# FFN up-projection: high and low token parts as one moving operand of 512 columns

**Profile.** The page is one execution under the profiler, slowest core; times in us unless marked ns, Lnnn a source line. Parts: engine busy times, 40 slices in busy tenths (PEclk is TensorE's granted clock), DMA queues, the critical chain, the costliest instruction groups (busy, mean ns, idle before and its releaser), DMA issues.

```text
span 850.6 us, 16138 instructions
## 1 busy us (share of the span) xinstructions
PE 828.7 (97%) x6634; PEld 676.5 (80%) x6634; DVE 489.5 (58%) x842; ACT 378.4 (44%) x572; POOL 58.3 (7%) x93
## 2 busy tenths in 40 slices
PE   6999999999999999999999999999999999999996
PEld 6999998999999988998898999999855555555552
DVE  4455667766766778666763445486753333333335
ACT  4555664455445556376453544554421111111123
POOL 0210031000000000200110000000110000000010
PEclk9999999999999999999999999999999999999999
DMA  9864462565556562544333332559989999999991
GB/s 288 278 216 133 137 178 86 194 198 165 181 196 197 174 220 78 173 149 149 100 101 100 100 101 71 178 196 412 359 332 409 409 409 409 409 408 409 409 375 52
DMA packets 102482, 194.35 MB, mean 228 GB/s; under 512 B 4669, under 2 KB 70560, under 8 KB 102288
## 3 DMA queue, kind: packets, MB, share of 16 engines
q1 hardware_dynamic: 99664, 185.61, 60.8%
q0 software_dynamic: 2176, 5.66, 2.0%
q10 hardware_dynamic: 576, 2.14, 0.7%
HBM read 192.34 MB, written 1.05 MB: 227 GB/s over the span
## 4 chain that ended last, share of the span: by engine, by line
PE 87%; DVE 6%; ACT 3%; issue 2%; DMA 1%; DVEq 0%; ACTq 0%
PE PG L2025 14%; PE PG L2617 14%; PE PG L2027 13%; PE PG L2026 13%; PE PG L2639 7%; PE PM L2648 4%; PE PM L2025 2%; PE PM L2027 2%; PE PM L2026 2%; ACT whi L836 2%; PE PG L2626 1%; PE PM L2470 1%; DVE wlo L1345 1%; PE PG L2085 1%; PE PM L2101 1%
## 5 line engine op out<-in xcount | busy, mean ns | idle before, releaser
L2025 PE MATMUL PG<-hT_hi,whi 128*128 128x256 f32 (+1 forms) x816 | 235.5, 289 | 0.1
L2027 PE MATMUL PG<-hT_hi,wlo 128*128 128x256 f32 (+1 forms) x816 | 230.5, 282 | 0.0
L2026 PE MATMUL PG<-hT_lo,whi 128*128 128x256 f32 (+1 forms) x816 | 230.3, 282 | 0.0
L1345 DVE TENSOR_TENSOR wlo<-raw,whi 128x2048 fp32r<-128x2048 f32 x74 | 169.5, 2291 | 72.3 <-ACT whi L836 72.1
L2025 PEld LDWEIGHTS PG<-hT_hi,whi 128*128 128x128 f32 x816 | 153.8, 189 | 6.3 <-issue 3.0
L2027 PEld LDWEIGHTS PG<-hT_hi,wlo 128*128 128x128 f32 x816 | 154.1, 189 | 0.0
L2026 PEld LDWEIGHTS PG<-hT_lo,whi 128*128 128x128 f32 x816 | 153.6, 188 | 0.2
L836 ACT ACTIVATE whi<-raw 128x2048 fp32r<-128x2048 f32 x74 | 141.3, 1910 | 24.7 <-PE PG L2027 22.3
L2617 PE MATMUL PG<-expert_w,xw 128*64 128x256 f32 x992 | 113.9, 382 | 0.0
L2617 PEld LDWEIGHTS PG<-expert_w,xw 128*64 128x64 f32 x992 | 68.6, 137 | 36.4 <-issue 5.2
L1936 DVE SCALAR_TENSOR_TENSOR y_lo<-PG,small,y_hi 128x512 fp32r<-128x512 f32 x31 | 23.3, 750 | 125.5 <-ACT y_hi L1264 125.5
(11 more groups left out here) (519 smaller groups left out, 1323.8 us busy)
## 6 DMA issues: line engine op xcount, KB each, us to landing
expert_w<-in_expert_w_gate SPq DMA_DIRECT2D x64, 512.0 KB, 15.4
expert_w<-in_expert_w_up SPq DMA_DIRECT2D x64, 512.0 KB, 15.8
expert_w<-in_expert_w_down SPq DMA_DIRECT2D x32, 1024.0 KB, 16.9
raw<-in_ffn_w_up SPq DMA_DIRECT2D x22, 1024.0 KB, 5.1
raw<-in_w_in SPq DMA_DIRECT2D x22, 1024.0 KB, 5.2
raw<-in_moba_w_qkv SPq DMA_DIRECT2D x12, 1024.0 KB, 5.9
raw<-in_ffn_w_down SPq DMA_DIRECT2D x11, 1024.0 KB, 4.9
raw<-in_moba_w_o SPq DMA_DIRECT2D x4, 1024.0 KB, 5.1
```

Source lines behind the costliest of these rows:

```text
L1345: dve.tensor_tensor(lo_of(n), raw[:, n % R, :], hi_of(n).bitcast(F32), ALU.subtract).then_inc(s_lo, 1)
L2025: pe.matmul(dst, lh, rh, start=start, stop=False, **kw)
L2026: pe.matmul(dst, lh, rl, start=False, stop=False, **kw)
L2027: return pe.matmul(dst, ll, rh, start=False, stop=stop, **kw)
```

**Timings so far.**

| what | value |
|---|---|
| time, median of 3 runs | 852.75 us (852.39 to 852.83) |
| time of the profiled execution | 852.38 us, span 850.6 us |
| PE busy, whole span | 828.7 us, 97% |
| ACT, DVE busy, whole span | 378.4 us (44%), 489.5 us (58%) |
| stretch 172 to 204 us (FFN), 32 us | PE 32.00, PEld 29.63, DVE 22.97, ACT 15.89 us busy |
| waits of PE in 152 to 307 us | longest 0.4 us, for `wlo` |
| ACT `y_hi<-PG`, 128x512 out of PSUM | 688 ns mean |
| DVE `y_lo<-PG,small,y_hi`, 128x512 out of PSUM | 750 ns mean |
| TensorE clock granted | 1.00 in every FFN stretch |

**Reference program.**

```python
def _conv_ffn(x, w_up, conv_w, conv_b, w_down):
    u = _causal_dwconv(x @ w_up, conv_w, conv_b)
    gate, up = jnp.split(u, 2, axis=-1)
    return (jax.nn.silu(gate) * up) @ w_down
```

**Patch.** The two parts of the tokens become two halves of one tensor, `hT`. One matmul with the high weights takes both halves (512 columns) and fills a whole bank; the product with the low weights (256 columns) adds to the bank's first half. ScalarE copies the second halves of two banks to SBUF, VectorE adds the first halves; taps and bias then work from SBUF. The order of work on ScalarE and VectorE within a step is changed as well. The last step's up features stay in the old form.

```diff
-        hT_hi = place("hT_hi", [P, KD, NT], 29440, F32R)
-        hT_lo = place("hT_lo", [P, KD, NT], 38144, F32R)
+        hT = place("hT", [P, 2, KD, NT], 29440, F32R)
+        hT_hi, hT_lo = hT[:, 0, :, :], hT[:, 1, :, :]
...
# ScalarE
-            def affine(j, dst, bank, tile0, s_done, par, cnt, gran):
+            def affine(dst, src, tile0, s_done, par, s_src, count):
+                act.wait_ge(s_src, count)
+                for f in range(2):
+                    act.activation(dst[:, par, f, :], src[:, f, :], ACT.Identity,
+                                   scale=col(2 * 2 * FT + tile0 + f), bias=col(3 * 2 * FT + tile0 + f)).then_inc(s_done, 1)
+
+            def low_product(dst, bank, s_done, gran):
                 act.wait_ge(s_gran, gran)
-                for f in range(2):
-                    act.activation(dst[:, par, f, :], PG[:, bank + f, 0:SEQ], ACT.Identity,
-                                   scale=col(2 * 2 * FT + tile0 + f), bias=col(3 * 2 * FT + tile0 + f)).then_inc(s_done, 1)
+                act.activation(dst[:, :, :], PG[:, bank:bank + 2, SEQ:2 * SEQ], ACT.Copy).then_inc(s_done, 1)
 
             def ffn_step(n, j, par, it, first=False, last=False):
 
-                affine(j, cgate, 0, 2 * j, s_gaff, par, None, n + 1 + 6 * it)
+                low_product(gate_pre, 0, s_gaff, n + 1 + 6 * it)
                 hi_part(n + 2, it)
-                act.wait_ge(s_gconv, j + 1)
+                affine(cgate, gate_pre, 2 * j, s_gaff, par, s_gsum, j + 1)
+                act.wait_ge(s_gtap, 3 * j + 3)
                 act.activation(cgate[:, par, :, :], cgate[:, par, :, :], ACT.Silu).then_inc(s_gsilu, 1)
+                if not last:
+                    low_product(up_pre, 2, s_uaff, n + 2 + 6 * it)
+                hi_part(n + 3, it)
                 if last:
-                    hi_part(n + 3, it)
-                affine(j, cup, 2, FT + 2 * j, s_uaff, par, None, n + 2 + 6 * it)
-                if not last:
-                    hi_part(n + 3, it)
+                    affine(cup, PG[:, 2:4, 0:SEQ], FT + 2 * j, s_uaff, par, s_gran, n + 2)
                 else:
+                    affine(cup, up_pre, FT + 2 * j, s_uaff, par, s_usum, j + 1)
+                if not first:
                     hi_part(n + 4, it)
                 act.wait_ge(s_hid, j + 1)
                 act.activation(hid_hi[:, par, :, :], hid[:, par, :, :], ACT.Copy).then_inc(s_hidhi, 1)
-                if not first and not last:
-                    hi_part(n + 4, it)
...
# VectorE
+            def both_parts(dst, bank, s_sum, s_aff, j):
+
+                dve.wait_ge(s_aff, 3 * j + 1)
+                dve.tensor_tensor(dst[:, :, :], PG[:, bank:bank + 2, 0:SEQ], dst[:, :, :], ALU.add).then_inc(s_sum, 1)
...
             def ffn_step(n, j, par, it, first=False, last=False):
-                taps(cgate, par, 0, 2 * j, s_gaff, s_gtap, s_gconv, j)
+                both_parts(gate_pre, 0, s_gsum, s_gaff, j)
                 lo_part(n + 2, it)
+                taps(cgate, gate_pre, par, 2 * j, s_gaff, s_gtap, j, 3 * j + 2)
                 if last:
                     lo_part(n + 3, it)
-                taps(cup, par, 2, FT + 2 * j, s_uaff, s_utap, s_uconv, j)
-                if not last:
+                    taps(cup, PG[:, 2:4, 0:SEQ], par, FT + 2 * j, s_uaff, s_utap, j, 3 * j + 1)
+                else:
+                    both_parts(up_pre, 2, s_usum, s_uaff, j)
                     lo_part(n + 3, it)
+                    taps(cup, up_pre, par, FT + 2 * j, s_uaff, s_utap, j, 3 * j + 2)
                 dve.wait_ge(s_gsilu, j + 1)
-                dve.wait_ge(s_uconv, j + 1)
+                dve.wait_ge(s_utap, 3 * j + 3)
                 dve.tensor_tensor(hid[:, par, :, :], cgate[:, par, :, :], cup[:, par, :, :], ALU.mult).then_inc(s_hid, 1)
+                if not first and not last:
+                    lo_part(n + 4, it)
                 dve.wait_ge(s_hidhi, j + 1)
                 dve.tensor_tensor(hid_lo[:, par, :, :], hid[:, par, :, :], hid_hi[:, par, :, :].bitcast(F32), ALU.subtract).then_inc(s_hidlo, 1)
-                if not first:
+                if last:
                     lo_part(n + 4, it)
...
# TensorE
+            def split2(bank, lh, ll, r, start, stop):
+
+                pe.matmul(bank, lh, r, start=start, stop=False, skip_group_check=True)
+                return pe.matmul(bank[:, 0:SEQ], ll, r[:, 0, :], start=False, stop=stop, skip_group_check=True)
...
+            def features_wide(n, bank, it=0, halves=None):
+
+                pe.wait_ge(s_lo, n + 1 + 6 * it)
+                hw, lw = w_of(n)
+                for f in range(2):
+                    for k in range(KD):
...
+                        mm = split2(PG[:, bank + f, :], hw[:, k, P * f:P * f + P], lw[:, k, P * f:P * f + P], hT[:, :, k, 0:SEQ], k == 0, k == KD - 1)
+                mm.then_inc(s_gran, 1)
...
                 if not first:
-                    pe.wait_ge(s_gconv, j)
+                    pe.wait_ge(s_gsum, j)
...
-                features(n, 0, hT_hi, hT_lo, slice(0, SEQ), it, halves=(s_xlo, 7, 8) if first else None)
+                features_wide(n, 0, it, halves=(s_xlo, 7, 8) if first else None)
                 if not first:
-                    pe.wait_ge(s_uconv, j)
-                features(n + 1, 2, hT_hi, hT_lo, slice(0, SEQ), it)
+                    pe.wait_ge(s_usum, j)
+                if last:
+                    features(n + 1, 2, hT_hi, hT_lo, slice(0, SEQ))
+                else:
+                    features_wide(n + 1, 2, it)
```

More of the change, by code:

```diff
@@ L140, in build @@
         MT = place("MT", [META, D], PH + 92160)
+        gate_pre = place("gate_pre", [P, 2, SEQ], PH + 98304)
+        up_pre = place("up_pre", [P, 2, SEQ], PH + 98304 + 2048)
         ln_cols_rows = place("ln_cols_rows", [2 * KD, P], PH + 97280)
@@ L173, in build @@
         s_colsT, s_cols = sem("s_colsT"), sem("s_cols")
-        s_gaff, s_gtap, s_gconv, s_gsilu, s_uaff, s_utap, s_uconv, s_hid, s_hidhi, s_hidlo = (
-            sem(n) for n in ("s_gaff", "s_gtap", "s_gconv", "s_gsilu", "s_uaff", "s_utap", "s_uconv", "s_hid", "s_hidhi", "s_hidlo"))
+        s_gaff, s_gtap, s_gsum, s_gsilu, s_uaff, s_utap, s_usum, s_hid, s_hidhi, s_hidlo = (
+            sem(n) for n in ("s_gaff", "s_gtap", "s_gsum", "s_gsilu", "s_uaff", "s_utap", "s_usum", "s_hid", "s_hidhi", "s_hidlo"))
         s_parts, s_mmv, s_mrt, s_metaln = sem("s_parts"), sem("s_mmv"), sem("s_mrt"), sem("s_metaln")
@@ L1448, in col, with taps @@
                 return cols[:, bass.ds(i, n)]
-            def taps(dst, par, bank, tile0, s_aff, s_tap, s_conv, j):
+            def both_parts(dst, bank, s_sum, s_aff, j):
+                dve.wait_ge(s_aff, 3 * j + 1)
+                dve.tensor_tensor(dst[:, :, :], PG[:, bank:bank + 2, 0:SEQ], dst[:, :, :], ALU.add).then_inc(s_sum, 1)
+            def taps(dst, src, par, tile0, s_aff, s_tap, j, affined):
                 for back in (1, 2):
@@ L1454, in taps @@
                         if back == 1:
-                            dve.wait_ge(s_aff, 2 * j + f + 1)
+                            dve.wait_ge(s_aff, affined + f)
                         elif f == 0:
-                            dve.wait_ge(s_tap, 2 * j + 2)
-                        ins = dve.scalar_tensor_tensor(dst[:, par, f, back:SEQ], PG[:, bank + f, 0:SEQ - back],
+                            dve.wait_ge(s_tap, 3 * j + 2)
+                        ins = dve.scalar_tensor_tensor(dst[:, par, f, back:SEQ], src[:, f, 0:SEQ - back],
                                                        col((2 - back) * 2 * FT + tile0 + f), dst[:, par, f, back:SEQ],
                                                        ALU.mult, ALU.add)
-                        if back == 1:
+                        if back == 1 or f == 1:
                             ins.then_inc(s_tap, 1)
-                        elif f == 1:
-                            ins.then_inc(s_conv, 1)
             def ffn_step(n, j, par, it, first=False, last=False):
-                taps(cgate, par, 0, 2 * j, s_gaff, s_gtap, s_gconv, j)
+                both_parts(gate_pre, 0, s_gsum, s_gaff, j)
                 lo_part(n + 2, it)
+                taps(cgate, gate_pre, par, 2 * j, s_gaff, s_gtap, j, 3 * j + 2)
                 if last:
                     lo_part(n + 3, it)
-                taps(cup, par, 2, FT + 2 * j, s_uaff, s_utap, s_uconv, j)
-                if not last:
+                    taps(cup, PG[:, 2:4, 0:SEQ], par, FT + 2 * j, s_uaff, s_utap, j, 3 * j + 1)
+                else:
+                    both_parts(up_pre, 2, s_usum, s_uaff, j)
                     lo_part(n + 3, it)
+                    taps(cup, up_pre, par, FT + 2 * j, s_uaff, s_utap, j, 3 * j + 2)
                 dve.wait_ge(s_gsilu, j + 1)
-                dve.wait_ge(s_uconv, j + 1)
+                dve.wait_ge(s_utap, 3 * j + 3)
                 dve.tensor_tensor(hid[:, par, :, :], cgate[:, par, :, :], cup[:, par, :, :], ALU.mult).then_inc(s_hid, 1)
```

(29 more changed lines are left out.)

**Effect.** Run time went up by 1.9%.

The changed kernel takes 868.85 us (median of 4 runs, 868.69 to 869.07) against 852.79 us for the kernel before on the same chip: a ratio of 1.0188, 95% interval 1.0176 to 1.0200. That is 16.1 us slower, and above the stated range, which ended at 868 us.

A forecast was written before the change was run, and what follows sets the result against it. TensorE sets the FFN stage's time, but late weights would make it wait: 11 times 1.1 us, merging's saving already taken off, adds 12 us to the kernel before, giving 864.5 us, range 859 to 868 us.

The forecast's parts named there:

- The main cause: FFN loop: taps behind the low part delay SiLU, and next weights behind it; chain 12.0 to 12.3 us against 10.8.
- a similar delay: Last FFN step: SiLU is late there too, counted at 1.1 us like each of the ten steps before.
- The first two steps: Start of the FFN stage: no separate term, counted among the ten steps at 1.1 us each.
- The steps of the loop: Ten FFN steps: TensorE waits 1.2 to 1.4 us ahead of each gate block, less 0.1 to 0.2 us saved.
- The copy out of the bank: ScalarE's copy of a bank, twice in the FFN chain: 0.69 us each, as y_hi in the table.
- Taps that read SBUF: FFN taps: may be a little shorter than 0.49 us, taking up to 0.25 us off each step.
- What the merging saves: TensorE in the FFN stage: 32 merged pairs save about 0.003 us each, 0.1 to 0.2 us a step, below 2 us in all.

**Why the prediction was wrong.**

**The main cause was named rightly.** The forecast was a slower kernel, because the new order on ScalarE and VectorE closes a chain from one gate bank to the next gate block's weights: copy, high part, low part, taps, SiLU, copy, high part, low part. The chain is in the trace, instruction by instruction, and takes 11.9 us (209.73 to 221.60) where the kernel before needed its weights after 10.8 us. With the up bank's copy and the next high part moved ahead of SiLU, and nothing else, the kernel fell from 868.85 to 857.92 us; with the last step in its old form as well it fell to 852.03 us, and all of the 16.1 us was gone. The copies and additions stayed in that kernel in the first ten steps, so their amount is not the cause; nor is the merged matmul, which alone took the kernel before from 852.9 to 851.11 us and without which the changed kernel still takes 869.95 us.

**The step that failed is the last one, counted as "a similar delay" of 1.1 us.** It cost 6.2 us. In the loop the hidden features of a step are needed only a step later, and TensorE has the down-projection of the step before to do while SiLU is late. In the last step TensorE needs that step's own hidden features next. SiLU is late, so the high part of the last weights starts 7.0 us after ScalarE took the gate bank (316.30 to 323.30) where it started after 3.2 us before (306.48 to 309.71). Its low part, the up taps and the split stand behind it and end 3.7 us later than before, and TensorE stands idle for 4.03 us against 0.28 us before. Behind this wait the granted clock is 0.50, that is 1.2 GHz, and fourteen matmuls start 0.43 us apart instead of 0.23. The prediction had no term for the clock. With 17 matmuls of no use put into the wait, the clock stayed at 1.00 and the kernel fell from 868.85 to 866.29 us: 2.6 us of the loss are the clock's. With the last step alone in its old form (three narrow products, taps from the bank and ahead of the low part) the kernel took 863.24 us, 5.6 us less.

The Trainium skill, "TensorE: Matmul & The Clock Gate", Part 1, says that the clock gate has two states, 1.2 and 2.4 GHz, and that idleness of TensorE brings the lower one. The trace agrees for the wait of 4.03 us: 1.00 before it, 0.50 behind it. The same part gives 426.7 ns from start to start for 512 columns at the lower state, which the trace has too (332.05 to 332.48); at the upper state it gives 215.7 ns, and this kernel's matmuls are 0.23 us apart, which is what counts here.

**The first two steps were counted like the others, at 1.1 us each, and cost 3.5 us together.** TensorE waits there three times, 0.68, 1.92 and 1.35 us, each for a low part. The longest follows from the end of the first step: the up copy and the high part stand behind the late SiLU, and the up taps behind the low part, so the first hidden features are split at 155.91 where they were at 153.27 in the kernel before, ScalarE takes the second step's gate bank only behind that split, and the weights that hang on it are 2.2 us late. TensorE has no down-projection yet in the first step that would give them time. The load of SiLU's table (1.28 us) is not the reason: it ends at 146.35, and SiLU waits for taps until 148.1. Even with the loop's order mended the gate bank is taken at 155.35, right after the split, and TensorE waits 1.8 us; there the table load, from 149.64, does stand between the high part and SiLU.

**The steps of the loop were sized too high.** The prediction put the chain at 12.0 to 12.3 us and the loss at 1.1 us a step. They are 11.87 us and 0.79 us on average, 0.74 us in the step looked at here. The copy out of the bank was taken from a longer instruction at 0.69 us, takes 0.58 to 0.60 us, and the next instruction starts after 0.48 us; the chain has two copies, so this is 0.4 us. The chain is 1.05 us longer than the 10.82 us of before, but the stretch from the first matmul of the gate block to ScalarE's start on its bank is 0.31 us shorter (5.89 against 6.20 us), not just the 0.1 us that the merging gives there; the rest came with the copy in place of the two activations (with the merged matmul alone the stretch is 6.07 us). Taps that read SBUF were said to be perhaps a little shorter; they take 1.90 us in place of 1.95, so nothing to speak of.

**What the merging saves was sized rightly.** 0.1 to 0.2 us a step and under 2 us in all was the forecast; measured alone it is 1.8 us.

So 16.1 us were forecast as 12 us: 2.5 us too much in the eight middle steps (8.8 for 6.3 us) against 1.3 us too little in the first two (2.2 for 3.5 us) and 5.1 us too little in the last (1.1 for 6.2 us).

**What to carry to other kernels.**

When a change moves an instruction within an in-order engine, write down for each engine what now stands behind a wait that used to be met early: here the one wait of SiLU held up two instructions that fed TensorE, and the loss of 16.1 us is about nine times the 1.8 us that the merged matmul brings by itself. Cost the first and the last pass of a pipelined loop by themselves; here the last had no other work to hide a delay, and the time at half clock behind TensorE's 4.03 us of idleness added 2.6 us. Work added to engines that are half idle cost at most 1 us in ten steps (852.03 us against 851.11 us for the merged matmul alone), once it did not stand in the way of what TensorE waits for.

**What the hardware showed that was not expected.**

- A wait of 4.03 us put TensorE to half clock for fourteen matmuls. Waits of 1.8 to 1.9 us ahead of the second step's down-projection were followed by half clock in some kernels and not in others. It fell where both orders were mended (wait 1.76 us, granted clock 0.79 from 158 to 166 us), where only the loop's order was (0.68 from 162 to 166 us), and where only the last step had its old form (wait 1.93 us, 0.57 from 162 to 166 us). It stayed at 1.00 in the changed kernel (wait 1.92 us), in the one with the extra matmuls and in the one with three narrow products. What decides between them no run shows. The ten times of the kernel with both orders mended fall into two groups, 850.6 to 851.7 and 852.4 to 852.9 us, with mean granted clocks of 0.998 to 0.999 and 0.995 to 0.997; so a part of its spread goes with the clock.
- One ScalarE copy of 512 columns out of two banks takes 0.60 us, where two activations of 256 columns, with scale and bias, take 1.02 us together. This let the high part start 0.42 us sooner, which the changed kernel lost again behind SiLU. In the kernel with both orders mended the step is 16.63 us, against 16.83 us with the merged matmul alone, which fits weights that come sooner: the short waits of the weight loads ahead of gate blocks (up to 0.3 us in the kernel before) are gone there.
- Taps that read SBUF are no faster than taps that read the bank (1.90 against 1.95 us for four).
